# Moving the operand region of a decoder-layer kernel by 96 bytes in SBUF

## The diff under test

Three tensors of one word per partition (32 bytes each as placed) are allocated ahead of `xh` instead of behind `R`. All that lies between, from `xh` to `R` (operands, weight slots, constants), begins 96 bytes further on; `lt`, `ptab_sb` and everything from `free0` on keep their addresses. No instruction changes but for its addresses.

```diff
@@ -182,7 +182,11 @@
             at[1] = max(at[1], at[0])
         return nc.alloc_sbuf_tensor_at(name, shape, dt, offset=off)
 
+    neglam = sb("neglam", [P, 1])
+    gsub = sb("gsub", [P, 1])
+    sgn = sb("sgn", [P, 1])
     xh_at = top[0]
+    assert xh_at % 256 == 224
     xh = sb("xh", [P, KD, T], F32R)
     xl = sb("xl", [P, KD, T], F32R)
     wraw = sb("wraw", [P, RAW, UNIT])
@@ -193,9 +197,6 @@
     ones = sb("ones", [P, P])
     R_at = top[0]
     R = sb("R", [P, T])
-    neglam = sb("neglam", [P, 1])
-    gsub = sb("gsub", [P, 1])
-    sgn = sb("sgn", [P, 1])
     lt = sb("lt", [P, 4])
     ptab_sb = sb("ptab_sb", [1, DB * PAGES], I32)
     free0 = top[0]
```

## What the kernel has to compute

```python
def layer(x, conv_hist, attend, lp, lam, lam_init):
    z = rmsnorm(x, lp['g_pre_mix']) @ lp['w_in']             # 2048 x 5120
    u, va, q, k, vb = jnp.split(z, [...], axis=-1)
    ...
    a_out = chunk_gmlp(u, va, lp['w_s'], lp['b_s'])
    o = attend(q, k, vb, lam)                                # paged cache for the sample rows
    ...
    mix = jnp.concatenate([a_out, b_out], axis=-1) @ lp['w_out']   # 2048 x 2048
    h = x + rmsnorm(mix, lp['g_post_mix'])
    up = rmsnorm(h, lp['g_pre_ffn']) @ lp['w_up']            # 2048 x 11264
    c, new_hist = causal_dwconv(conv_hist, up, lp['w_conv'], lp['b_conv'])
    gate, val = jnp.split(c, 2, axis=-1)
    y = (jax.nn.gelu(gate) * val) @ lp['w_down']             # 5632 x 2048
    return h + rmsnorm(y, lp['g_post_ffn']), k, vb, new_hist, va
```

## The kernel as it stood

| what | value |
|---|---|
| time, median of three | 2606.62 us |
| span of the profiled execution | 2606.3 us |
| mean granted TensorE clock | 0.992 |
| TensorE (PE) busy | 2534.0 us, 97% |
| VectorE (DVE) busy | 1462.9 us, 56% |
| ScalarE (ACT) busy | 1015.1 us, 39% |
| GpSimd (POOL) busy | 731.3 us, 28% |
| DMA | 445.07 MB, mean 171 GB/s |

### Profiler output for the unedited kernel

The page is one execution under the profiler, slowest core; times in us unless marked ns, Lnnn a source line. Parts: engine busy times, 40 slices in busy tenths (PEclk is TensorE's granted clock), DMA queues, the critical chain, the costliest instruction groups (busy, mean ns, idle before and its releaser), DMA issues.

```text
span 2606.3 us, 50602 instructions
## 1 busy us (share of the span) xinstructions
PE 2534.0 (97%) x20120; PEld 2434.9 (93%) x20120; DVE 1462.9 (56%) x2100; ACT 1015.1 (39%) x1478; POOL 731.3 (28%) x547
## 2 busy tenths in 40 slices
PE   8999999999999999899999999999999999999997
PEld 7999977777779998899999999999999999999997
DVE  5000144554445478988888888888888202131347
ACT  5211134444335455444444444444444222222342
POOL 3433322122216400111111111111111433335774
PEclk9999999999999999999999999999999999999998
DMA  4333599999996563233333333333334342424654
GB/s 169 123 103 124 162 337 357 371 370 367 368 340 237 183 198 110 93 111 104 111 111 111 105 108 103 106 110 108 111 111 147 135 137 86 156 81 132 224 155 153
DMA packets 147370, 445.07 MB, mean 171 GB/s; under 512 B 17216, under 2 KB 39232, under 8 KB 145536
## 3 DMA queue, kind: packets, MB, share of 16 engines
q1 hardware_dynamic: 130608, 413.26, 46.9%
q10 hardware_dynamic: 15024, 24.70, 2.6%
q0 software_dynamic: 1568, 4.72, 0.5%
HBM read 406.05 MB, written 36.33 MB: 170 GB/s over the span
## 4 chain that ended last, share of the span: by engine, by line
PE 88%; DVE 5%; issue 3%; DMA 2%; ACT 1%; POOL 1%; SPq 1%; ACTq 1%; DVEq 0%; POOLq 0%
PE pb L2199 12%; PE pb L2201 12%; PE pb L2200 12%; PE pb L2225 7%; PE pb L2228 7%; PE pb L2227 7%; PE pb L413 5%; PE pb L415 5%; PE pb L414 5%; PE pb L2113 3%; PE pb L2115 3%; PE pb L2114 3%; PE pb L1993 2%; PE pb L1928 1%; DMA ua<-in_wstream 1%
## 5 line engine op out<-in xcount | busy, mean ns | idle before, releaser
L2199 PE MATMUL pb<-reg,uh 128*128 128x288 f32 x2408 | 713.5, 296 | 12.6 <-DVE u L1695 4.6
L2201 PE MATMUL pb<-reg,ul 128*128 128x288 f32 x2408 | 712.3, 296 | 0.0
L2200 PE MATMUL pb<-reg,uh 128*128 128x288 f32 x2408 | 708.5, 294 | 0.0
L1044 ACT ACTIVATE uh<-ua 128x1024 fp32r<-128x1024 f32 x301 | 317.8, 1057 | 436.5 <-PE pb L2201 203.8
L2199 PEld LDWEIGHTS pb<-reg,uh 128*128 128x128 f32 x2408 | 453.1, 188 | 14.4 <-issue 9.5
L2200 PEld LDWEIGHTS pb<-reg,uh 128*128 128x128 f32 x2408 | 455.8, 189 | 0.0
L2201 PEld LDWEIGHTS pb<-reg,ul 128*128 128x128 f32 x2408 | 454.1, 189 | 0.0
L1645 DVE TENSOR_TENSOR ul<-ua,uh 128x1024 fp32r<-128x1024 f32 x301 | 367.2, 1220 | 103.9 <-ACT uh L1044 103.7
L413 PE MATMUL pb<-xh,wh 128*128 128x288 f32 x1280 | 386.9, 302 | 13.5 <-DVE xl L1289 10.2
L414 PE MATMUL pb<-xl,wh 128*128 128x288 f32 x1280 | 379.1, 296 | 0.0
L415 PE MATMUL pb<-xh,wl 128*128 128x288 f32 x1280 | 378.0, 295 | 0.0
(11 more groups left out here) (254 smaller groups left out, 4379.8 us busy)
## 6 DMA issues: line engine op xcount, KB each, us to landing
ua<-in_wstream SPq DMA_DIRECT2D x292, 512.0 KB, 3.7
pg<-in_kpages SPq DMA_DIRECT2D x128, 512.0 KB, 5.9
pg<-in_vpages SPq DMA_DIRECT2D x128, 512.0 KB, 6.3
wraw<-in_wstream SPq DMA_DIRECT2D x82, 512.0 KB, 3.6
wraw<-in_wstream ACTq DMA_DIRECT2D x32, 512.0 KB, 6.6
wmore<-in_wstream SPq DMA_DIRECT2D x30, 512.0 KB, 3.9
g_d<-gv SPq DMA_DIRECT2D x44, 288.0 KB, 2.1
xh<-g_d SPq DMA_DIRECT2D x8, 1152.0 KB, 10.8
```

The costliest lines, as they stand in the source:

```text
L1044: sc.activation(uh[q % SLOTS][:], ua[src][:], ACT.Copy).then_inc(u_hi, 1)
L2199: te.matmul(out, whk, xhk, start=opens and k == 0, stop=False, skip_group_check=again)
L2200: te.matmul(out, whk, xlk, start=False, stop=False, skip_group_check=again)
L2201: m = te.matmul(out, wlk, xhk, start=False, stop=k == HK - 1, skip_group_check=again)
```

## A guess before measuring

The prediction took TensorE to bound the kernel nearly everywhere, other engines and DMA mostly hidden behind it. With 0 ns added to each matmul, 2606.6 + 0 gave about 2606 us, between 2599 and 2613 us.

## Timing with the edit

The kernel needs nearly the same time, 0.28% more.

The changed kernel takes 2614.03 us (median of seven runs, 2611.57 to 2616.85) against 2607.25 us for the kernel before in the same comparison: ratio 1.0028, 95% interval 1.0018 to 1.0038, that is 5 to 10 us slower. Its profiled execution took 2611.57 us with a span of 2609.8 us, 3.5 us above the span before.

The account below looks back on a forecast made before the run.

Parts of the forecast that it names:

- TensorE sets the time nearly everywhere: Whole kernel: TensorE bounds it nearly everywhere, busy 97% of the span and holding 88% of the chain of waits.
- Neither address is dearer: Down projection, moving operand: xl and xh at 128 and gbh at 224 modulo 256 cost the same, 296 ns against 296.
- no dependence: Weight loads: start does not matter; 188 ns from `ones` at 96 modulo 256, as at 128; `wT` at 0 takes 192.
- The term of the sum, 0 ns a matmul: All matmuls: the moved addresses add 0 ns to each, so 2606.6 + 0, about 2606 us.
- The rival that was named: Weight reads at the new start: 4 ns dearer, unhidden, on about 17,000 matmuls, 68 us, 2675 us; slower by over 0.2%: 0.15.

## Review

### Why the prediction was wrong

The prediction was 2606 us, between 2599 and 2613 us, from a sum in which no matmul changes its cost. The changed kernel took 2614.03 us against 2607.25 us.

Some names first. A round is one pass of seven products of the up projection. The first region of operands (`xh`, `xl` and four of those seven) moved together with the weight slots; the second region (`gbh`, `gbl` and the other three) stayed where it was. In the down projection, group 1 reads the second region, group 0 the first, with the same instructions. The distance is the operand's start less the weight slot's start, modulo 128 bytes.

- **That TensorE sets the time nearly everywhere** was right. It is busy for 97% of the span before and after, and the lost time is in its matmuls.
- **"Neither address is dearer" for the moving operand,** taken to mean that both regions ran at one rate, failed first. It rested on mean durations, 296 ns for both `xl` and `gbh`. A duration runs from issue to a modelled end and overlaps the next two matmuls; it is not what a matmul costs. By starts the kernel before took 132.2 ns a matmul on `gbh` (151.9 us for 1149 of them) and 133.3 ns on `xl` in group 0. So the trace before held the difference already, in its starts. The column used gave a hint (292 ns for the line that reads `gbl`, 295 for the same line on `xh`), but no measure: with the weight slots moved by 32 bytes alone, `gbl` had 295 ns at the quick rate of 132.2.
- **That weights at the new start show "no dependence"** failed in its inference. Loads of 188 ns from a start at 96 modulo 256 said nothing of the matmuls: the loads stayed at 187 to 192 ns after the change while the matmuls slowed. No start of an operand or of weights is dear by itself. It is the distance between the two that counts, and the change altered it: 0 before and after in the first region, 96 before and 0 after in the second.
- **The term of the sum, 0 ns a matmul,** should have been some 1.1 ns on about a quarter of the matmuls of 288 columns: three of seven products in each round of the up projection (22.305 us before, 22.400 us after, 4.1 us over 43 rounds) and group 1 of the down projection (151.9 us before, 153.2 us after, 1.3 us). The 4.1 us hold 0.3 ns a matmul on the two products that come right after these. Together 5.4 us of the 5 to 10 us measured.
- **The rival that was named,** weight reads 4 ns dearer on 17,000 matmuls for 68 us, had the right engine, and the wrong size and reach: the loads kept to 187 to 192 ns, and only a quarter of the matmuls slowed, by 1.1 ns.

The main cause: in the changed kernel, the second region's operands begin at the same place modulo 128 bytes as the weights that they are multiplied with, and those matmuls then follow each other at 133.3 ns in place of 132.2. That is 5.4 us of the 6.8 us between the medians. It is shown by moving the second region by the same 96 bytes with the change kept whole: 2608.47 us, ratio to the kernel before 1.0006 (0.9997 to 1.0016), with the matmuls on `gbh` back at 151.9 us and a round at 22.308 us. It is not the new start of the weights alone: with the weight slots of the kernel before moved by 64 bytes and its operands left in place, the first region became fast and the second slow, 2601.93 us in all; moved by 32 bytes, both were fast, 2598.03 us (ratio 0.9967, 0.9955 to 0.998). Had the new start itself been dear, restoring the distances could not have given the old time back.

Why TensorE is quicker at some distances stays open. No run looked below the matmul. Rows of an operand that do not alternate by 128 bytes follow another table, given below.

What stays unassigned is the difference between 5.4 us in the rows and the median's 6.8 us. Runs of one kernel spread by some 5 us (2606.17 to 2611.88 before, 2611.57 to 2616.85 after), so it is not resolved.

The Trainium skill, in "SBUF — State Buffer" under "Operand start alignment", asks only that an operand start at a multiple of its element size, and says of its measurements that they are "about legality, not speed". Every start here is legal by that rule; speed differed all the same, by 1.1 ns in 133.

### What to carry to other kernels

Read the cost of back-to-back matmuls from first and last starts over a long stretch, not from the duration of one: 290 to 297 ns in the rows was 132.2 or 133.3 ns in time, and half a nanosecond matters where there are 17,000 of them. When a layout moves one region, list for each stream how the moving operand lies to its weights, not where each lies by itself; if the streams come from several regions, place the weights last, at a distance that suits them all. A change of addresses alone can show in the time: weight slots moved by 32 bytes, to distances of 96 and 64, made the kernel before 8.8 us quicker.

### What the runs showed of the hardware

With float32r matmuls of 128x128 weights on 288 columns at the full clock, whose operand rows alternate by 128 bytes, the time from start to start depends on the operand's start less the weight slot's start modulo 128: 133.2 to 133.3 ns at 0 (first region before, both regions after) and at 32 (second region with the slots alone moved by 64 bytes), 132.1 to 132.4 ns at 64 (first region with the slots alone moved by 64 bytes) and at 96 (second region before). Two of the seven products in a round fell up to 0.5 ns below the slow rate where the product before them lay at another distance. Rows that all begin at one place modulo 256, as in the last two groups of the down projection, took 131.7 ns at a difference of 0 (before), 64 (slots alone moved by 64 bytes) and 96 (slots alone moved by 32), and 133.3 ns at 32 and 160 (slots alone moved by 96), 128 (before), 192 (slots alone moved by 64) and 224 (slots alone moved by 32), each in stretches without waits.

The quick matmuls on `gbh` and `gbl` before the change were uneven (127 to 138 ns from start to start), the slow ones after it even (132 to 134 ns). That is no sign of the rate: with the slots alone moved by 96 bytes the same stream was slow and ran from 126 to 138 ns. Mean durations do not follow the rate either: on `gbl` 292 ns at 132.2 ns before, 295 ns at 133.3 after, and 295 ns at 132.2 with the slots moved by 32 bytes.
